# An expert of 129 to 192 tokens: two jobs on two loads, or one job of five passes on one load

**Profile.** How to read it: one execution, slowest core, us unless ns; L and a number is a source line. 1 busy time by engine, 2 the same in 40 slices (tenths; PEclk the granted TensorE clock), 3 DMA queues, 4 the chain that set the end, 5 groups by cost and what they waited for, 6 DMA issues and landing times.

```text
span 1560.2 us, 20102 instructions
## 1 busy us (share of the span) xinstructions
PE 1491.7 (96%) x6756; PEld 1159.5 (74%) x6757; DVE 1139.1 (73%) x926; ACT 966.4 (62%) x888; POOL 11.4 (1%) x24
## 2 busy tenths in 40 slices
PE   7989999999888999999999999999999999999998
PEld 5778888877776676677887887776777888676676
DVE  4665445445757778878887987877887987877877
ACT  4654333434636667766775776676676676767775
POOL 0010000000000000000000000000000000000000
PEclk9999999999979999999999999999999999999999
DMA  9366555541063999998998999899999899899995
GB/s 336 104 120 215 189 188 188 188 161 68 26 262 113 397 400 347 397 400 326 369 376 301 337 356 393 304 396 392 366 398 390 320 369 379 302 400 387 373 397 217
DMA packets 180561, 466.26 MB, mean 299 GB/s; under 512 B 7447, under 2 KB 9623, under 8 KB 162488
## 3 DMA queue, kind: packets, MB, share of 16 engines
q1 hardware_dynamic: 179408, 462.66, 79.2%
q0 software_dynamic: 1120, 3.25, 1.5%
q10 hardware_dynamic: 8, 0.00, 0.0%
HBM read 464.84 MB, written 1.05 MB: 299 GB/s over the span
## 4 chain that ended last, share of the span: by engine, by line
PE 71%; DVE 12%; ACT 6%; issue 6%; DMA 3%; DVEq 0%; ACTq 0%; SPq 0%
PE bank L496 69%; DVE wlo L1261 8%; ACT whi L960 5%; DMA raw<-in_e_up_dram 2%; DMA raw<-in_e_gate_dram 1%; DVE xs L1261 1%; PE bank L690 1%; DVE hT L1261 1%; PE bank L519 1%; DVE probs L1261 0%; ACT zs L1173 0%; DVE actT L1261 0%; ACT hT L998 0%; PE bank L638 0%; ACT probs L1059 0%
## 5 line engine op out<-in xcount | busy, mean ns | idle before, releaser
L1261 DVE TENSOR_TENSOR wlo<-raw,whi 128x2048 fp32r<-128x2048 f32 (+1 forms) x349 | 794.2, 2284 | 239.0 <-ACT whi L960 235.5
L960 ACT ACTIVATE whi<-raw 128x2048 fp32r<-128x2048 f32 x347 | 662.2, 1914 | 292.3 <-PE bank L496 216.4
L496 PE MATMUL bank<-whi,hT 128*128 128x512 f32 (+1 forms) x2112 | 737.6, 400 | 36.1 <-DVE wlo L1261 23.2
L496 PE MATMUL bank<-wlo,hT 128*128 128x512 f32 (+1 forms) x1392 | 543.8, 391 | 0.0
L496 PEld LDWEIGHTS bank<-whi,hT 128*128 128x128 f32 x2112 | 400.4, 191 | 147.1 <-DVE wlo L1261 43.6
L496 PEld LDWEIGHTS bank<-wlo,hT 128*128 128x128 f32 x1392 | 265.2, 191 | 50.3 <-issue 2.1
L496 PE MATMUL bank<-whi,actT 128*128 128x512 f32 x752 | 266.3, 409 | 3.9 <-DVE actT L1261 3.8
L496 PE MATMUL bank<-wlo,actT 128*128 128x512 f32 x472 | 185.9, 394 | 0.0
L496 PEld LDWEIGHTS bank<-whi,actT 128*128 128x128 f32 x752 | 141.9, 189 | 51.0 <-DVE wlo L1261 13.1
L496 PE MATMUL bank<-raw,zs 128*128 128x512 f32 x288 | 129.4, 592 | 0.0
L496 PEld LDWEIGHTS bank<-cst,zs 128*128 128x128 f32 x704 | 97.6, 195 | 13.6 <-issue 7.7
(11 more groups left out here) (155 smaller groups left out, 766.6 us busy)
## 6 DMA issues: line engine op xcount, KB each, us to landing
raw<-in_e_down_dram SPq DMA_DIRECT2D x126, 1024.0 KB, 7.9
raw<-in_e_up_dram SPq DMA_DIRECT2D x108, 1024.0 KB, 9.4
raw<-in_e_gate_dram SPq DMA_DIRECT2D x90, 1024.0 KB, 9.9
probsT<-in_e_gate_dram SPq DMA_DIRECT2D x18, 1024.0 KB, 6.4
raw<-in_ffn_gate_dram SPq DMA_DIRECT2D x14, 1024.0 KB, 5.1
raw<-in_ffn_up_dram SPq DMA_DIRECT2D x14, 1024.0 KB, 5.0
raw<-in_ffn_down_dram SPq DMA_DIRECT2D x14, 1024.0 KB, 4.8
raw<-in_w_in_dram SPq DMA_DIRECT2D x9, 1024.0 KB, 5.1
```

The source lines that it names most:

```text
L496: return nc.tensor.matmul(o, a, b, start=start, stop=stop)
L960: nc.scalar.activation(whi[:, off % SPL, :], src, ACT.Copy).then_inc(hi_ready, count)
L1261: return nc.vector.tensor_tensor(o, a, b, op)
```

**Starting point.**

| | us |
|---|---|
| median of 3 runs | 1557.2 (1556.93 to 1564.24) |
| profiled execution, its own time | 1561.99 |
| its span in the trace | 1560.2 |
| TensorE busy | 1491.7 (96%) |
| VectorE busy | 1139.1 (73%) |
| ScalarE busy | 966.4 (62%) |
| DMA | 466.26 MB, mean 299 GB/s |

**Computes.**

```python
D_MODEL, SEQ, D_FF, N_EXPERTS, TOP_K = 1024, 256, 3584, 8, 2

def swiglu(h, w_gate, w_up, w_down):
    return (jax.nn.silu(h @ w_gate) * (h @ w_up)) @ w_down

def moe_swiglu(h, w_router, e_gate, e_up, e_down):
    B, S, D = h.shape
    t = h.reshape(B * S, D)
    logits = (t @ w_router).astype(jnp.float32)
    top_vals, top_idx = lax.top_k(logits, TOP_K)
    top_w = jax.nn.softmax(top_vals, axis=-1)
    gates = jnp.sum(jax.nn.one_hot(top_idx, N_EXPERTS, dtype=jnp.float32) * top_w[..., None], axis=1)
    out = jnp.zeros_like(t)
    for e in range(N_EXPERTS):
        out = out + gates[:, e:e + 1].astype(t.dtype) * swiglu(t, e_gate[e], e_up[e], e_down[e])
    return out.reshape(B, S, D)
```

**Change tried.** Slots of an expert are numbered for up to 192 tokens in one job, and a second job exists only above that. A job's class is 0 (up to 64 tokens, packed), 1 (up to 128, wide) or 2 (129 to 192, tailed); each engine branches on it. The tailed job runs three passes for its first 128 tokens and two packed passes for up to 64 more on the same split weights. The selections, among them one for the tail, are made at the head of each job.

```diff
-NJ = 12
+NJ = 10
+SLOTS = 2 * P
+FULL = P + HALFP
...
+            def tailed(n, after_gate0, before_last, y_free, tokens):      # TensorE
...
+                def main(w, half, to_bank, first=False):
+
+                    for b in range(4):
+                        k = 4 * half + b
+                        if first:
+                            tokens(k)
+                        mm3(bank[to_bank][:], xT[:, k, :, 0], xT[:, k, :, 1], *w[b], half == 0 and b == 0,
+                            half == 1 and b == 3)
+
+                def extra(w, half, to_bank):
+
+                    for b in range(4):
+                        k = 4 * half + b
+                        mm(bank[to_bank][:], xtailP[:, k, :], w[b][0], half == 0 and b == 0, False)
+                        m = mm(bank[to_bank][:], xtailP[:, k, :], w[b][1], False, half == 1 and b == 3)
+                    m.then_inc(w_used, 1)
...
+                pe.wait_ge(lo_ready, base + 1)
+                main(blocks(0), 0, 0, True)
+                pe.wait_ge(tl_dve, n * TAIL_DVE + 2)
+                for k in range(KD):
+                    for t in range(TT):
+                        m = mm(bank[3][:, k * HALFP:(k + 1) * HALFP], hs[:, t, k * P:(k + 1) * P], selGT[:, t, :],
+                               t == 0, t == TT - 1)
+                m.then_inc(tl_pe, 1)
+                pe.wait_ge(lo_ready, base + 2)
+                main(blocks(1), 1, 0, True)
+                pe.wait_ge(tl_dve, n * TAIL_DVE + 3)
+                extra(blocks(0), 0, 1)
+                extra(blocks(1), 1, 1)
+                after_gate0()
+                proj(base + 2, 2, 0, 2)
+                gate_T(0)
+                proj(base + 3, 3, 1, 2)
+
+                def body(j, first):
+                    g = base + 4 + j * 6
+                    pe.wait_ge(mo.silu, (n7 + j + 1) * 2)
+                    pe.wait_ge(tl_act, n * TAIL_ACT + 4 * j + 3)
+                    proj(g, 4, 0, 0)
+                    act_T(mo, 1, n7 + j, 2)
+                    up_T(j)
+                    proj(g + 1, 5, 1, 0)
+                    pe.wait_ge(mo.lo, (n7 + j) * 2 + 2)
+                    pe.wait_ge(tl_dve, n * TAIL_DVE + 2 * j + 5)
+                    proj(g + 2, 6, 0, 2)
+                    if first:
+                        y_free()
+                    down2(j, g + 3, 7, 0, first, False)
+                    down2(j, g + 4, 8, 1, False, False)
+                    gate_T(j + 1)
+                    proj(g + 5, 9, 1, 2)
...
+                scatter(selST, ytail, (2, 3, 6, 7), tl_pe)
...
             with pe.Fori(0, njobs) as n:
-                wide = read_wide(pe, n)
+                kind = read_class(pe, n)
...
-                with pe.If(wide == 1):
-                    swiglu(mo, 1, lambda k, t: xT[:, k, :, 0], lambda k, t: xT[:, k, :, 1],
-                           n * JOBG + moe_base, moe_base, n * JF, after_gate0=scatter_last,
-                           before_last=gather_next, y_free=y_free, tokens=job_split)
-                with pe.Else():
+                with pe.If(kind == 0):
                     packed(n * JOBG + moe_base, n * LAPS + moe_base // RAW - 1, n * JF,
                            scatter_last, gather_next, y_free, job_split)
+                    no_tail()
+                with pe.Else():
+                    with pe.If(kind == 1):
+                        swiglu(mo, 1, lambda k, t: xT[:, k, :, 0], lambda k, t: xT[:, k, :, 1],
+                               n * JOBG + moe_base, moe_base, n * JF, after_gate0=scatter_last,
+                               before_last=gather_next, y_free=y_free, tokens=job_split)
+                        no_tail()
+                    with pe.Else():
+                        tailed(n, scatter_last, gather_next, y_free, job_split)
...
-                nc.vector.tensor_scalar(big, count, float(P), None, ALU.is_gt)
+                nc.vector.tensor_scalar(big, count, float(FULL), None, ALU.is_gt)
...
             with dve.Fori(0, njobs) as n:                               # VectorE
                 base_v[0] = n * STEPS
...
-                def next_way_in():
-
-                    nc.vector.tensor_scalar(sidx, sidx, float(P), None, ALU.add)
-                    link(nc.vector.tensor_scalar(iota, iota, float(P), None, ALU.add))
-                    select_tokens(selG, tmpS, iota, sel_s, link)
...
+                steps[0] = start_steps
+                link(nc.vector.tensor_scalar(iota, iota, float(SLOTS), None, ALU.add))
+                select_tokens(selGT, tmpT, iota[:, 0:HALFP], tl_dve, link, gslotT, HALFP)
+                select_tokens(selG, tmpS, iota, sel_s, link)
+                if_steps = steps[0]
+                split_lo(n * JOBG + moe_base + 2, moe_base + 2, granule(2))
+                with dve.If(kind == 0):
+                    steps[0] = if_steps
+                    packed(n * JOBG + moe_base, granule, n * JF, scattered, lambda: way_back(sidx[:, 1:2]), x_next)
+                    no_tail()
...
-                    swiglu(mo, 1, n * JOBG + moe_base, moe_base, granule, n * JF, start=scattered,
-                           middle=(lambda: way_back(sidx[:, 0:1]), next_way_in), before_last=x_next, done=AHEAD)
...
+                        swiglu(mo, 1, n * JOBG + moe_base, moe_base, granule, n * JF, start=scattered,
+                               way_back=lambda: way_back(sidx[:, 0:1]), before_last=x_next, done=AHEAD + 1)
```

More of the change, by code:

```diff
@@ L195, in build_trunk @@
         jexp = cols(2 * NJ + 1)
-        sidx = cols(2)
+        sidx = cols(3)
+        gslotT = cols(2 * TT, 2, TT)
         assert at[0] <= 640
@@ L843, in packed, with blocks, proj, fold_T @@
                     down_split(JF - 1, base + JOBG - 2 + half, JOBG - 2 + half, half, True)
+            def tailed(n, after_gate0, before_last, y_free, tokens):
+                base, n7 = n * JOBG + moe_base, n * JF
+                def main(w, half, to_bank, first=False):
[11 more added lines that the diff above has]
+                    m.then_inc(w_used, 1)
+                def blocks(i):
+                    return [block_of((moe_base + i) % SPL, b) for b in range(4)]
+                def proj(g, i, half, to_bank):
+                    pe.wait_ge(lo_ready, g + 1)
+                    main(blocks(i), half, to_bank)
+                    extra(blocks(i), half, to_bank + 1)
+                def fold_T(rows_, to_bank):
+                    for b in range(4):
+                        m = mm(bank[to_bank][:, b * HALFP:(b + 1) * HALFP], down_rows(rows_, b), fold, True, True)
+                    m.then_inc(tl_pe, 1)
+                def gate_T(j):
+                    pe.wait_ge(tl_act, n * TAIL_ACT + 4 * j + 2)
+                    fold_T(gcopy, 1)
+                def up_T(j):
+                    pe.wait_ge(tl_act, n * TAIL_ACT + 4 * j + 4)
+                    fold_T(ucopy, 3)
+                def down2(j, g, i, half, first, last):
+                    pe.wait_ge(lo_ready, g + 1)
+                    pe.wait_ge(mo.lo, (n7 + j) * 2 + 2)
+                    w = blocks(i)
+                    for kk in range(2):
+                        for c in range(2):
+                            b = 2 * half + kk
+                            mm3(bank[4 + c][:], actThi[:, 0, b, :], actTlo[:, 0, b, :], *w[2 * kk + c],
+                                first and half == 0 and kk == 0, last and half == 1 and kk == 1)
+                    pe.wait_ge(tl_dve, n * TAIL_DVE + 2 * j + 6)
+                    for kk in range(2):
+                        for c in range(2):
+                            b = 2 * half + kk
+                            mm(bank[6 + c][:], atailK[:, b, :], w[2 * kk + c][0], first and half == 0 and kk == 0, False)
+                            m = mm(bank[6 + c][:], atailK[:, b, :], w[2 * kk + c][1], False, last and half == 1 and kk == 1)
+                    m.then_inc(w_used, 1)
+                pe.wait_ge(lo_ready, base + 1)
[5 more added lines that the diff above has]
+                               t == 0, t == TT - 1)
+                m.then_inc(tl_pe, 1)
+                pe.wait_ge(lo_ready, base + 2)
[15 more added lines that the diff above has]
+                    proj(g + 1, 5, 1, 0)
+                    pe.wait_ge(mo.lo, (n7 + j) * 2 + 2)
+                    pe.wait_ge(tl_dve, n * TAIL_DVE + 2 * j + 5)
[6 more added lines that the diff above has]
+                    proj(g + 5, 9, 1, 2)
+                body(0, True)
+                with pe.Fori(1, JF - 1) as j:
+                    body(j, False)
+                j = JF - 1
+                before_last(0)
+                act_T(mo, 1, n7 + j, 2)
+                up_T(j)
+                pe.wait_ge(tl_act, n * TAIL_ACT + 4 * j + 3)
+                before_last(1)
+                for half in range(2):
+                    pe.wait_ge(lo_ready, base + JOBG - 1 + half)
+                pe.wait_ge(tl_dve, n * TAIL_DVE + 2 * j + 6)
+                for half in range(2):
+                    w = blocks(JOBG - 2 + half)
```

(196 more changed lines are left out.)

90 lines of the change are left out of this document (51 added, 39 removed).

**Forecast.** Wide jobs were taken as bound by TensorE, packed ones by their loads. 1557 - 114.5 (packed job) + 88 (tail) + 3 (new waits) + 8 (heads) = 1541.5 us, predicted as 1542 us, range 1529 to 1554.

**Outcome.** Change in run time: +0.7%.

| | before | after |
|---|---|---|
| median (7 runs each), us | 1559.64 | 1571.37 |
| lowest to highest, us | 1556.93 to 1564.56 | 1568.29 to 1574.4 |
| ratio after to before | | 1.007 (95% interval 1.0054 to 1.0087) |
| profiled execution, its own time / its span | 1561.99 / 1560.2 | 1568.29 / 1566.5 |

The kernel became slower by about 12 us, although it loads 44 MB less. The head of the page after: busy us, share and instructions of each engine, what the DMA moved, and the issues of the expert weights.

The account below looks back on a forecast made before the run.

Parts of the forecast that it names:

- The packed job dropped: Ninth job, second job of the expert with 129 to 192 tokens, from 1432.6 to 1546.9: dropping it saves some 114.5 us.
- The tail: Two passes added to the same expert's TensorE-bound wide job: matmuls 75, folds 7, scatter 3.6, gather about 2, together 88 us.
- 3 us of new waits: Allowance of 3 us for new waits between the engines, beside the 88 us of the two added passes.
- The selections at the jobs' heads: Selections moved to each job's head delay the first VectorE split: 1 us on each of eight jobs, 8 us.
- The rival that the forecast named: Selections ahead of splits cost 32 us over eight jobs, tail stalls TensorE 7 us: 1569.5 us; chance of slower 0.06.

**Why the prediction was wrong: the heads of the jobs, and the price of the tail.**

The forecast was 1542 us, faster by 15.5; measured were 1571.4 beside 1559.6.

The main cause: joining the jobs gained 11 to 12 us, but the rest of the change, which every job meets at its head, cost 24 us. With the nine jobs of before, never taking the joined job, the changed program took 1583.1 us against 1559.4; with the joined job in use it took 1571.4. (Before, there are nine jobs, of which the third, the fourth and the seventh are wide and the others packed; in the changed kernel the fourth is the joined one and the ninth is gone.) Two terms of the forecast were too low by about as much: the heads by 15 to 16 us, the tail on the wide job by 13. With the heads at the forecast 8 us the kernel would still have been some 3 us faster; with the tail at the forecast 91 us it would have been level with before.

- **The packed job dropped, 114.5 us.** Right: the kernel before without this job (the second one, of up to 64 tokens, of the expert with 129 to 192) took 115.0 us less. The two times that the forecast names for it, 1432.6 and 1546.9, lie 114.3 us apart.
- **The tail, the same tokens as two more passes in the wide job: 88 us and 3 us of new waits.** Too low by 13 us; it cost about 104 us, the changed kernel less the same kernel with its tail left out (1571.4 - 1467.4). The kind of the cost was right: inside the joined job TensorE is busy 30.00 us of 30. A chunk there takes 30.0 us (911.26 to 941.26) against 17.2 in a wide job before (725.29 to 742.45), so seven chunks are 90 us longer, where the forecast had 82. Matmuls start 0.233 us apart, not 0.222, a figure that came from dividing a stretch by its count of about 90 instructions; 336 of them are 78 us, not 75. And the row of 1.04 us that the forecast took for a pair of folds (matmuls that add the high and the low part) is one fold; 14 of them, overlapping their neighbours, add the rest, about 12 us and not 7. The tail's gather took 3.7 us, not 2, its scatter 3.6 us. At the end of the joined job a wait of 2.3 us instead of 0.95 is followed by 40 matmuls in 11.0 us instead of 9.3, part of them at the lower clock.
- **The selections at the jobs' heads, 1 us on each of eight jobs.** The step that failed most. The heads cost 23 to 24 us (23.1 with eight jobs in both kernels, 23.7 with nine), in two parts.
  - *The place of the selections, about 13 us.* With them moved back into the chunks and the joined job kept, the kernel took 1558.1 us instead of 1571.4. The forecast looked at the selection of tokens, ahead of the first split, and at TensorE's wait of 1.35 us for VectorE there. That wait stayed at 1.35 us; at the wide head VectorE's own pause behind the selection fell from 4.12 to 1.91 us. The dearer one, by the timelines (no run moved one alone), is the selection for the way back, right ahead of the first product of gate and up. It is 1.3 us of work and lengthens TensorE's wait at each wide head from 0.45 to 1.94 us, and in jobs 3 and 7 TensorE then runs part of the next 24 matmuls at 1.2 GHz (7.4 us instead of 5.8). The wait comes each time, the fall of the clock does not: it followed 7 of 12 such waits of 1.9 us in four profiled kernels with the selections at the head. Job 7, a wide one, grew by 3.0 us, 1.5 of wait and 1.5 of clock; with nine jobs, where the clock stayed up there, it grew by 1.4. Packed jobs have a new wait of 1.3 us behind the same selection and grew by about 1 us. With the selections moved back, job 7 is at 128.6 us, 0.7 over before.
  - *The longer program, about 10 us.* It isn't in the forecast at all. The size is what 23 to 24 us leave beside the 13; the cause is shown in part. TensorE stands still for 4.9, 4.0 and 1.7 us at three heads with no engine's work to wait for, and the first two are again followed by matmuls at half the clock. (The third, behind the joined job, is absent where that job doesn't run, so it belongs to the 104 us of the tail.) The kernel before has one such gap in its profile, 4.1 us ahead of its first job, which the changed one no longer has, and the first scatter comes 6.8 us earlier. Without its ninth job, by a change of one constant, it had no such gap there but a wait of 2.4 us for VectorE, and its first scatter was 2.8 us earlier; so this gap is not a fixed price of its code. Taking only the joined job's code out of TensorE's program, where it never ran, removed the gap of 4.4 us at the fourth job's head and made the job that holds it 7.3 us shorter; the whole kernel fell from 1583.1 to 1575.4 us, with intervals of the ratio that overlap. A gap of 6.0 us at the second job's head stayed, and its cause is open. That these gaps are waits for instructions is inferred from this and from the instruction queue: it moved 30 packets in the changed kernel against 16 before, one or two of them during each gap, others where TensorE didn't stop. Taking out the code that never ran brought it from 20 to 16, and none was left at the fourth job's head. By the Trainium skill, "Advanced Engine Details and Errata", section "ISA Cache", code is held in lines of 16 KB, 256 instructions; the queue's 0.49 MB in 30 packets are 16 KB a packet, which agrees.
- **The rival that the forecast named, 1569.5 us.** Near the measured time by luck: it put 32 us on the selections, whose place cost 13, nothing on the longer program, 88 us on the tail, and 7 us on stalls inside the joined job, where the profile shows none from 910 to 940 us.

The sum: 115.0 for the packed job less about 104 for the tail is a gain of 11; 13 for the selections' place and 10 for the program are a loss of 23 to 24; together 12 to 13 us slower, measured 11.7. It closes by construction, as the same runs stand on both sides and the 10 us are what the other parts leave; of these, 7 are seen in a trace of an experiment. What checks it is that the loss outside the joined job came out alike with eight jobs and with nine, 23.1 and 23.7 us.

**What to carry to other kernels.**

A job that is bound by its loads hides most of its matmuls, so moving them to a job that is bound by TensorE gives back only the difference of the two bounds: here 115 against 104 us, for 44 MB less traffic. Price what a change does to every round of a loop apart from what it does to the one round that it is about: 1.3 us of small work in front of the product that TensorE waits for cost 1.5 us, and 3.0 us where the clock fell after the wait. And a further branch in a loop may not be free even where it is never taken: look for gaps without a releaser at the head behind the first round of each kind.

**What the runs showed of the hardware.**

A wait of TensorE of 1.9 us, after a stretch at full clock, was followed by matmuls at 1.2 GHz that began some 1.6 us after it resumed (0.23 us apart at 728.90, 0.43 from 730.00), so that a wait can cost nearly its own length again. It need not: of 12 waits of 1.87 to 1.95 us at wide and joined heads in four profiled kernels, each at the same place of a job, 7 were followed by a stretch with a granted clock of 0.79 and 5 by one of 1.00. Code that TensorE never executed brought a gap: with it in the program the fourth job began after a pause of 4.4 us without any engine to wait for, without it at once; the kernel's times, 1583.1 and 1575.4 us, have intervals that overlap.
